# A hybrid decoder layer on eight cores: decay differences ahead of key sums, own copy and beta

**Profile.** How to read it: one execution, slowest core, us unless ns; L and a number is a source line. 1 busy time by engine, 2 the same in 40 slices (tenths; PEclk the granted TensorE clock), 3 DMA queues, 4 the chain that set the end, 5 groups by cost and what they waited for, 6 DMA issues and landing times.

```text
span 332.4 us, 4719 instructions; the slowest of 8 cores (326.5 to 332.4 us)
## 1 busy us (share of the span) xinstructions
PE 317.6 (96%) x1955; PEld 192.7 (58%) x1955; DVE 150.3 (45%) x328; ACT 110.1 (33%) x208; POOL 35.1 (11%) x25
## 2 busy tenths in 40 slices
PE   8789999999899999999989999999999999999995
PEld 6658765765576665678869534246784533334332
DVE  0638999697948975355685324020130300002003
ACT  2545337647417431367441311033403210004101
POOL 0004423232343040000000000000000000000000
PEclk9999999999799999999999999699999989999998
DMA  7999960747607849799999999999909999999980
GB/s 167 310 245 337 368 240 20 262 135 252 237 2 258 331 171 302 254 335 323 328 337 353 322 343 340 353 343 338 344 21 314 305 333 321 346 339 347 343 356 32
DMA packets 13637, 91.48 MB, mean 275 GB/s; under 512 B 1520, under 2 KB 2032, under 8 KB 3888
## 3 DMA queue, kind: packets, MB, share of 16 engines
q1 hardware_dynamic: 13392, 89.87, 80.1%
q0 software_dynamic: 224, 1.31, 1.2%
HBM read 90.91 MB, written 0.26 MB: 274 GB/s over the span
## 4 chain that ended last, share of the span: by engine, by line
PE 86%; DVE 5%; ACT 4%; DMA 3%; issue 1%; DVEq 0%; SPq 0%; ACTq 0%
PE banks L535 15%; PE banks L1038 9%; PE banks L509 8%; PE banks L510 8%; PE banks L511 8%; PE banks L1058 6%; PE banks L1043 3%; DMA xraw<-first 3%; PE banks L990 2%; PE banks L974 2%; PE banks L1020 2%; PE banks L575 1%; PE banks L928 1%; PE banks L639 1%; PE banks L745 1%
## 5 line engine op out<-in xcount | busy, mean ns | idle before, releaser
L509 PE MATMUL banks<-xh,wlo 128*128 128x512 f32 x112 | 45.6, 407 | 3.1 <-DVE wlo L1365 2.0
L510 PE MATMUL banks<-xl,whi 128*128 128x512 f32 x112 | 44.4, 397 | 0.0
L511 PE MATMUL banks<-xh,whi 128*128 128x512 f32 x112 | 44.2, 395 | 0.0
L456 POOL TENSOR_TENSOR wlo<-slot,whi 128x1024 fp32r<-128x1024 f32 x11 | 26.7, 2427 | 54.2 <-ACT whi L1077 54.2
L1038 PE MATMUL banks<-slot,xnT 128*64 128x512 f32 x128 | 29.9, 611 | 0.0
L509 PEld LDWEIGHTS banks<-xh,wlo 128*128 128x128 f32 x112 | 21.3, 190 | 9.8 <-DVE wlo L1365 3.0
L1396 DVE SCALAR_TENSOR_TENSOR kvT<-pads,cst,kvT 128x512 f32<-128x512 f32 x24 | 24.0, 1001 | 0.9
L511 PEld LDWEIGHTS banks<-xh,whi 128*128 128x128 f32 x112 | 21.4, 192 | 4.7
L510 PEld LDWEIGHTS banks<-xl,whi 128*128 128x128 f32 x112 | 21.5, 192 | 4.1
L535 PE MATMUL banks<-slot,xo 128*64 128x512 f32 x96 | 23.0, 604 | 0.0
L1751 DVE BATCH_NORM_STATS2 small<-banks 128x6 f32<-128x512 f32 x3 | 2.1, 699 | 43.2 <-PE banks L535 22.4
(11 more groups left out here) (337 smaller groups left out, 499.5 us busy)
## 6 DMA issues: line engine op xcount, KB each, us to landing
slot<-stream SPq DMA_DIRECT2D x48, 1024.0 KB, 11.2
slot<-ffn_main SPq DMA_DIRECT2D x16, 1024.0 KB, 15.0
slot<-ffn_down SPq DMA_DIRECT2D x11, 1024.0 KB, 26.6
slot<-ffn_rest SPq DMA_DIRECT2D x8, 768.0 KB, 14.4
xraw<-first SPq DMA_DIRECT2D x4, 768.0 KB, 10.9
mN<-memN POOLq DMA_DIRECT2D x1, 1024.0 KB, 11.8
cst<-table SPq DMA_DIRECT2D x1, 975.0 KB, 20.2
posi<-pos SPq DMA_DIRECT2D x1, 256.0 KB, 17.2
```

Of the source, the lines that this page charges most:

```text
L456: pool.tensor_tensor(wlo[:, n % 2, :], slots[at][:, (n % 2) * KD * P:(n % 2 + 1) * KD * P], whi[:, n % 2, :].bitcast(F32), ALU.subtract).t ...
L509: mm(ps, lo[:, c], xh[:, k, :], start=k == 0, stop=False)
L510: mm(ps, hi[:, c], xl[:, k, :], start=False, stop=False)
L511: last = mm(ps, hi[:, c], xh[:, k, :], start=False, stop=k == KD - 1)
```

**Old kernel.**

| | before |
|---|---|
| time, median of 3 runs | 343.98 us (332.5 to 356.6) |
| time of the profiled execution | 334.07 us |
| span of its slowest core (core 6) | 332.4 us |
| spans of the eight cores | 326.5 to 332.4 us |
| mean granted clock: cores 1, 6 | 0.999, 0.975 |
| busy: TensorE, VectorE, ScalarE, GpSimd | 96%, 45%, 33%, 11% |
| chain that ended last: TensorE, VectorE, ScalarE, DMA | 86%, 5%, 4%, 3% |
| read from HBM | 90.91 MB, 274 GB/s over the span |

**Reference program.**

```python
kg = l2norm(heads(kg))
g = -jnp.exp(a_log) * jax.nn.softplus(a + dt_bias)
beta = jax.nn.sigmoid(b)
...
gc = jnp.cumsum(g, axis=-1)
decay = jnp.exp(jnp.where(incl, gc[..., :, None] - gc[..., None, :], -jnp.inf))
k_beta = k * beta[..., None]
a_mat = jnp.where(strict, jnp.einsum('bhnid,bhnjd->bhnij', k_beta, k) * decay, 0.0)
...
attn = jnp.einsum('bhnid,bhnjd->bhnij', q, k) * decay
q_dec = q * jnp.exp(gc)[..., None]
k_tail = k * jnp.exp(g_last[..., None] - gc)[..., None]
```

**Patch.** On VectorE the sum of squares of a key head becomes a function of its own, and head 3's is called between the decay differences of heads 1 and 2. The own copy of the keys and the three operations for beta follow the differences of head 3. On ScalarE the logarithm and the exponential for the key lengths follow the decay exponentials of all heads. No operation is added, removed or resized.

```diff
--- before.py
+++ after.py
@@ -1149,11 +1149,11 @@
                 act.activation(expq[:, h, :], pb[3 - h % 2][:, OWN:S], ACT.Exp).then_inc(expq_done, 1)
                 act.activation(decay[:, h, :], decay[:, h, :], ACT.Exp).then_inc(dexp_done, 1)
 
+            for h in range(H):
+                decays(h)
             act.wait_ge(ss_done, H)
             ch.link(act.activation(keys_len, keys_ss, ACT.Ln, bias=eps_rms))
             act.activation(keys_len, keys_len, ACT.Exp, scale=0.5).then_inc(len_done, 1)
-            for h in range(H):
-                decays(h)
             tile_out(9)
 
             def value_rows(h):
@@ -1464,20 +1464,20 @@
                 dve.tensor_tensor(units(kdec[:, h, :])[:, 1:R], ps[:, 1:R], per_unit(egc, h)[:, 1:R], ALU.mult).then_inc(kn_done, 1)
                 dve.tensor_tensor(units(ktail[:, h, :])[:, 0:R - 1], ps[:, 0:R - 1], per_unit(etail, h)[:, 0:R - 1],
                                   ALU.mult).then_inc(kn_done, 1)
+
+            def key_sums(h):
                 dve.tensor_reduce(keys_ss_v[:, :, h], units(keys_sq[:, h % 2, :]), AX_X, ALU.add).then_inc(ss_done, 1)
 
             dve.wait_ge(scal_act, 6)
             key_rows(0)
+            key_sums(0)
             conv(7)
             key_rows(1)
+            key_sums(1)
             key_rows(2)
+            key_sums(2)
             dve.wait_ge(rope_done, 1)
             key_rows(3)
-            dve.tensor_copy(kown[:, :, :], kvT[:, 0:H, S - P:S]).then_inc(kown_done, 1)
-            dve.wait_ge(ss_done, H)
-            ch.link(dve.tensor_scalar(keys_inv, keys_ss, eps_rms, None, ALU.add))
-            ch.link(dve.reciprocal(keys_inv, keys_inv))
-            ch.link(dve.tensor_tensor(beta_n, beta, keys_inv, ALU.mult))
             nv = GDN_CONV * 3 * H
 
             def blocks(n):
@@ -1487,13 +1487,24 @@
                     place = vecT[:, nv + 32 * n + 16 * a:nv + 32 * n + 16 * a + 16].unsqueeze(2).to_broadcast([P, 16, N_CMP])
                     dve.tensor_tensor(blk[:, n, 16 * a:16 * a + 16, 0:N_CMP], seg, place, ALU.add).then_inc(blk_done, 1)
 
-            for h in range(H):
+            def decay_steps(h):
                 dve.wait_ge(gcb_ps, h + 1)
                 for c in range(R):
                     u = c * H + h
                     last = dve.tensor_scalar(decay[:, h, chunk(c)], pb[3 - h % 2][:, chunk(c)], gcgl[:, u:u + 1], 0.0,
                                              ALU.subtract, ALU.min)
                 last.then_inc(dmin_done, 1)
+
+            decay_steps(0)
+            decay_steps(1)
+            key_sums(3)
+            decay_steps(2)
+            decay_steps(3)
+            dve.tensor_copy(kown[:, :, :], kvT[:, 0:H, S - P:S]).then_inc(kown_done, 1)
+            dve.wait_ge(ss_done, H)
+            ch.link(dve.tensor_scalar(keys_inv, keys_ss, eps_rms, None, ALU.add))
+            ch.link(dve.reciprocal(keys_inv, keys_inv))
+            ch.link(dve.tensor_tensor(beta_n, beta, keys_inv, ALU.mult))
             rope_keys(0)
 
             def level(l):
```

**Predicted.** The prediction took TensorE to set the end, with 86% of the span. Idle stretches of 1.34 us and a clock term of about 1.7 us gave 1.3 to 3.0 us, 2.2 counted: 343.98 less 2.2 is 341.8 us, range 331 to 346.

**Outcome.** Run time went down by 0.89%.

Over eight runs of each kernel in turn on one chip, the ratio of after to before was 0.9911, with a 95% interval of 0.9884 to 0.9937: faster by 3.0 us of some 334 (2.1 to 3.9). Executions in which one die ran at a lower clock than the other (three of eight before, up to 356.6 us; four of eight after, up to 382 us) are left out of the ratio, but they pull the medians, so of these times only the ratio is read.

A forecast was written before the change was run, and what follows sets the result against it.

The forecast's parts named there:

- the mechanism: Before the third and fourth row-sum matmul: VectorE work ahead of the differences delays exponentials that free TensorE's banks; 1.3 to 3.0 us.
- base: Time of the whole kernel before the change, from which the gain was subtracted: 343.98 us.
- the differences would start 1.8 us earlier: VectorE's decay differences, at 83.05 us before, would start from about 81.3 us once sum, copy and beta moved.
- both waits: TensorE's idle stretches before the third and fourth row-sum matmul, 0.80 + 0.54 = 1.34 us, should go.
- the lower bound of 331 us: Low end of the forecast range for the whole kernel, 331 to 346 us, mostly the spread of earlier runs.
- the clock: Window tile behind the waits: granted clock 0.76 on core 6 would probably stay high, worth about 1.7 us.
- The way to the other side: Another clock drop on the slowest core, or VectorE's later key rotation, makes the kernel 1 us slower, at 345 us.
- The key rotation: VectorE's key rotation, now later, could hold the product chain; one of two ways to end 1 us slower.
- The table load that ScalarE gets more: On ScalarE, one additional table load, claimed to be off the path; no size given.

**Why the prediction had the mechanism right, but its base too high and its terms too small.**

The main cause of the gain is that TensorE no longer idles before the last two row sums of the decay. On every core that takes 1.67 us from the stretch between the weight load ahead of them and the window tile behind them (4.20 to 2.53 us). And the granted clock no longer falls in that tile, which takes 1.62 us more from it (7.19 to 5.57 us) on the cores where it fell before, four of eight, the slowest among them. Together it is 3.3 us on the slowest core of before; measured were 3.0 us (2.1 to 3.9).

- **The mechanism was right.** The forecast said that sum, copy and beta in front of the differences hold the exponentials and through them the two banks, that the differences would start 1.8 us earlier, and that both waits would go. Against the weight load the differences start 1.86 us earlier, and the two row sums run back to back, with no wait, on all cores.
- **The step that failed is the base.** The forecast of 341.8 us was 343.98 less 2.2, and 343.98 us was the median of three executions of before (332.5, 343.98 and 356.6 us). The median of eight was 334.66 us, and the profiled execution of before, known in advance, took 334.07 us: the base to take the gain from. The four shortest executions after took 329.96 to 331.51 us, three of them below the lower bound of 331 us. That bound did not fit the forecast's own sum either: the shortest execution of before, 332.5 us, less 1.3 to 3.0 us is 331.2 to 329.5 us. So the base was some 10 us too high, while the gain was 0.8 us too low, and 2.2 us still lies within its measured interval.
- **In the gain, the clock was counted at about half.** Of the sum of 1.3 to 3.0 us the forecast counted 2.2, since the clock was probable only. The effect was full: the clock stayed at 1.00 in that window on all eight cores. That the idle time was the cause is shown by the kernel that multiplied zeros in the waits: no waiting time won, clock 1.00 on all cores, 1.2 us faster (ratio 0.9965, 0.9946 to 0.9984). In all, the clock fell there on 7 of 16 cores in the two traces with both waits, and on none of 40 in the five traces in which they were filled or gone, or only the wait of 0.54 us was left.
- **The waits were also sized too small, 1.34 against 1.67 us.** The forecast added up the idle times that the trace prints. But the record of one row-sum product is 0.50 us long, while two of them back to back took 0.72 us together, so the second added 0.22 us. A wait after a short product is longer than the idle time printed: start to start it was 1.03 us, against 0.22. Read from start to start, with the same steps where nothing waits, the stretch would have given about 1.67 us in advance.
- **The way to the other side did not come in this stretch, and only in part later.** The key rotation, later now, did not hold the key products, which start at 89.70 us on core 6. The clock did fall once more, however, in a later stage, and some cores waited for weights: see the last section.
- **The table load that ScalarE gets more is indeed off the path.** The key lengths now need two loads, from 86.96 to 89.86 us on core 6, and the tile's copy follows at 90.00 us. Moving ScalarE's part alone changed nothing (ratio 0.9991, 0.9973 to 1.0008), but VectorE's alone, with the logarithm and its table load left in front of the exponentials, cost 2.2 us (ratio 1.0066, 1.0036 to 1.0096).

The Trainium skill, page "TensorE: Matmul & The Clock Gate", section "HAM oscillation — how this bites in real kernels", describes the loss of clock behind a wait: TensorE falls to half rate after it has stood waiting and runs the next work cold. The traces agree in kind: behind the waits the granted clock was 0.76 over 7 us, part of it at 1.2 GHz, and 1.00 once they were filled or gone. They differ in scale: the waits described there are several times as long, while here 0.80 and 0.54 us, with one short product between them, were enough on some cores.

**What to carry to other kernels.**

Where TensorE sets the end, price a short wait twice: by its time from start to start of the instructions around it, and by the granted clock of the work behind it, core by core, since the slowest core counts. Look at what stands in program order before the operation that frees its bank, and move everything first used later behind it, on all engines of that chain at once: here one engine's half was worth nothing and the other's alone cost 2.2 us. If the wait can't be removed, matrix products on zeros in an unused bank can keep the clock; here they did on all eight cores and won 1.2 us. And take the base of a forecast from the executions that agree, not from a median of three that spread over 24 us.

**What the runs showed that was not expected.**

- **The clock falls core by core, not always.** With the same waits of 0.80 and 0.54 us, four of eight cores lost clock in the profiled execution of before and three in the one with ScalarE's half alone; with one wait of 2.29 us it was seven of eight; with 0.54 us alone, or none, it was none. What decides on a core is open.
- **Part of the gain may go again later.** In 245 to 262 us the granted clock was 1.00 on all cores before, and 0.90 to 0.91 after on cores 3, 4 and 6 (0.85 and 0.89 on cores 0 and 1, which stayed low to the end). The windows of core 4, before and after:

```profile
core 4: us, PE busy (x) PEld busy (x) DVE busy (x) ACT busy (x) POOL busy (x), PEclk, DMA share, GB/s
...
245.00:262.00 17.00, 16.24 (x114) 7.95 (x112) 3.02 (x9) 5.25 (x11) 0.00 (x0) 1.00 1.02 342
```

```profile
core 4: us, PE busy (x) PEld busy (x) DVE busy (x) ACT busy (x) POOL busy (x), PEclk, DMA share, GB/s
...
245.00:262.00 17.00, 16.27 (x100) 8.03 (x98) 3.02 (x9) 5.43 (x11) 0.00 (x0) 0.90 1.00 326
```

With the waits filled, cores 0, 2 and 6 showed 0.93 to 0.98 there. At 0.90 over 17 us a core loses up to 1.7 us. Whether the change causes these drops is not shown: before it, too, core 6 stood at 0.96 in 262 to 305 us, and so did core 4 in 305 to 325 us.
- **TensorE also waits for weights near the end, and unevenly.** Before, the waits for the weights of the down projection (L1058) came to 0 us on core 6 and 2.3 us on core 0; after, to 0.7 us on core 6 and 2.2 us on core 2, where they had been 0.8 us. They grew on some cores and shrank on others, so no loss is laid to the change. But with only beta and the key lengths moved behind the differences the slowest core waited 3.6 us there at full clock. That may be why this kernel gained 1.5 us (0.8 to 2.2) and not the 2.4 us that the changed stretch alone would give; it was not tried.
- **A table load took 1.28 us and nothing more.** ScalarE's timeline after, core 6:

```profile
86.31 0.63 ACT L1150 ACTIVATE decay<-decay 128x512 f32<-128x512 f32 x1
...
86.96 1.28 ACT L1155 ACT_TABLE_LOAD   x1
...
88.25 0.31 ACT L1155 ACTIVATE small<-small,cst 128x16 f32<-128x16 f32 x1
...
88.58 1.28 ACT L1156 ACT_TABLE_LOAD   x1
```

The load for the logarithm started at 86.96 us, and the logarithm itself at 88.25 us, 1.29 us later. The Trainium skill, page "ScalarE: Activation LUTs", section "What ACT_TABLE_LOAD costs", gives the same 1283 ns for the load, and adds a drain of some 1380 ns to each switch; in this trace the load began 0.02 us after the exponential before it ended (86.31 + 0.63 us), so there is no room for that drain here.
